# Three transformer blocks on one core: both heads' merges share TensorE's four quarter tiles, and five stages start or end in another order

## What was changed

- `merge` takes both heads at once. `both_heads` puts head 0 into the column half equal to the row half and head 1 into the opposite one, so that four successive calls name four different quarter tiles; head 1's result lies in PSUM with its partition halves swapped, and `grow` for steps 5 and 6 swaps them back (`flip`). The merge waits for both heads' sums (`U4_1`, `U5_1`) before its first matmul.
- Sliding-window attention: the last head pair's rotation (`sines(last)`) moves from before `value(1)` into the attention loop, at step 3 (DVE).
- First iteration of the recurrence: ACT loads its function table at the start of the iteration, and makes `h_high[1]` after the copies `T`; POOL makes `k_sum` ahead of `hidden_low`/`second_low`, and splits the late weight tile at iteration 4 and not 0.
- Differential attention: POOL splits the query weights before it makes the four bias tiles, and makes those one at a time between the tiles of the key weights.
- Memory attention: three of the four k tiles that `fill("c", 0, 4)` multiplied after the last head sum come before it.

```diff
-        def product(bank, col, lhs, rhs):
+        def product(bank, col, lhs, rhs, flip=0):
             for q in range(2):
                 for p in range(2):
-                    mm = pe.matmul(bank[hf(p), col + C * q:col + C * q + C], lhs(hf(p), q), rhs(hf(p), q), start=True, stop=True)
+                    mm = pe.matmul(bank[hf(p ^ flip), col + C * q:col + C * q + C], lhs(hf(p), q), rhs(hf(p), q), start=True, stop=True)
             return mm
+
+        def both_heads(into, col, lhs, rhs):
+
+            last = [None, None]
+            for q in range(2):
+                for p in range(2):
+                    for h in range(2):
+                        last[h] = pe.matmul(into[h][hf(p ^ h), col + C * q:col + C * q + C], lhs(hf(p), h, q), rhs(hf(p), h, q),
+                                            start=True, stop=True)
+            return last
...
-            p2.inc(product(PI[h], 0, lhs, u), f"U{s}_{h}")
-
-        def merge(i, h, m):
-            u = lambda r, q: R.U[i % 2][r, h, q, :]
+            p2.inc(product(PI[h], 0, lhs, u, flip=h if s > 4 else 0), f"U{s}_{h}")
+
+        def merge(i, m):
+            u = lambda r, h, q: R.U[i % 2][r, h, q, :]
             if m == 1:
-                a2.wait(pe, i, f"T_{h}")
-            d2.wait(pe, i, f"U{m + 3}_{h}")
-            product(PJ[h], 0, half_of(R.NM, h, m), u)
-            p2.inc(product(PJ[h], P, u, lambda r, q: eye[r, :]), f"Q{m}_{h}")
+                a2.wait(pe, i, "T_1")
+            d2.wait(pe, i, f"U{m + 3}_1")
+            both_heads(PJ, 0, halves_of(R.NM, m), u)
+            mm = both_heads(PJ, P, u, lambda r, h, q: eye[r, :])
+            for h in range(2):
+                p2.inc(mm[h], f"Q{m}_{h}")
...
@@ ACT, recurrence
+                if i == 0:
+                    act.preload_act_table_set("natural_log_exp_and_others")
...
-                if i == 0:
-                    act.preload_act_table_set("natural_log_exp_and_others")
-                    act.activation(R.h_high[1], R.a1h, ACT.Copy).then_inc(h_high, 1)
...
                     ev("T", h, R.TK[i % 2][:, h, :], 384)
+                if i == 0:
+                    act.activation(R.h_high[1], R.a1h, ACT.Copy).then_inc(h_high, 1)
...
@@ POOL, recurrence
+            if c == 0:
+                k_sum(j)
             if i == 0:
                 hidden_low(0)
                 second_low(1)
                 hidden_low(1)
-            if c == 0:
-                k_sum(j)
-            if i == 0:
+            if i == TT:
                 advance_tiles(tiles_of["rw_g1"][0:1])
...
@@ PE, projections
+            if seq[-1][0] == "c_q":
+                fill("c", 0, 3)
             small(len(seq))
             if seq[-1][0] == "c_q":
-                fill("c", 0, 4)
+                fill("c", 3, 4)
...
@@ POOL, differential attention
-        for h in range(4):
+        advance("a_q")
+        for h, t in enumerate(tiles_of["a_k"]):
+            advance_tiles([t])
             pool.tensor_scalar(B.biasA[:, h, :], B.dist, -SLOPE_A[h], None, ALU.mult).then_inc(bias_ready, 1)
-        advance("a_q", "a_k", "a_v")
+        advance("a_v")
...
@@ DVE, sliding-window attention
-            sines(last)
             value(1)
+            return lambda: sines(last)
...
+                if s == 3:
+                    last_sines()
```

More of the change, by code:

```diff
@@ L774, in scores, with halves_of @@
             p2.inc(mm, "A")
-        def product(bank, col, lhs, rhs):
+        def product(bank, col, lhs, rhs, flip=0):
             for q in range(2):
                 for p in range(2):
-                    mm = pe.matmul(bank[hf(p), col + C * q:col + C * q + C], lhs(hf(p), q), rhs(hf(p), q), start=True, stop=True)
+                    mm = pe.matmul(bank[hf(p ^ flip), col + C * q:col + C * q + C], lhs(hf(p), q), rhs(hf(p), q), start=True, stop=True)
             return mm
+        def both_heads(into, col, lhs, rhs):
[6 more added lines that the diff above has]
+            return last
         def half_of(buf, h, k):
             return lambda r, q: buf[r, h, k, C * q:C * q + C]
+        def halves_of(buf, k):
+            return lambda r, h, q: buf[r, h, k, C * q:C * q + C]
         def square(i, h, s):
@@ L947, in pe_rwkv @@
                 aux(i, 1)
-                for h in range(2):
-                    merge(i, h, 1)
+                merge(i, 1)
                 for h in range(2):
@@ L955, in pe_rwkv @@
             if off:
-                for h in range(2):
-                    merge(i, h, 2)
+                merge(i, 2)
                 for h in range(2):
@@ L2587, in attend, with attend_swa @@
                             dve.tensor_reduce(nm, mxc[:, a:a + 2], AX.X, ALU.max, negate=True).then_inc(AT_N, 1)
-        def attend_swa():
+        def attend_swa(last_sines):
             band = kview(kp_swa, 1, "band")
             for s in range(len(PAIRS) + 7):
+                if s == 3:
+                    last_sines()
                 if s < len(PAIRS):
@@ L2726, in _ @@
         dve.wait_ge(N_RS, 1)
-        swa_heads()
+        last_sines = swa_heads()
         move_values("swa_v", lambda f: M.v[:, :, f * P:(f + 1) * P])
-        attend_swa()
+        attend_swa(last_sines)
         add_x("swa_o", "ch0")
```

## What the kernel has to compute

```python
def wkv7_scan(r, w, k, v, a, bb, reverse):
    def step(state, inp):
        r_t, w_t, k_t, v_t, a_t, b_t = inp
        sa = jnp.einsum('bhvk,bhk->bhv', state, a_t)
        state = state * w_t[:, :, None, :] + sa[..., None] * b_t[:, :, None, :] + v_t[..., None] * k_t[:, :, None, :]
        y = jnp.einsum('bhvk,bhk->bhv', state, r_t)
        return state, y
...
q = rope_slice(rms_norm(q, q_gain), cos, sin, 0)      # sliding-window attention
k = rope_slice(rms_norm(k, k_gain), cos, sin, 0)
...
s = s - slopes[None, :, None, None, None] * dist[None, None, None]   # differential attention
...
cq = rms_norm_2(cq.reshape(b, t, C_HEADS, C_HEAD_DIM), c_q_norm[l])  # memory attention
```

## Where the time went without the edit

| | before |
|---|---|
| time, median of 3 runs | 2857.4 us (2849.94 to 2857.96) |
| profiled execution: its own time, its span | 2856.87 us, 2855.0 us |
| PE busy | 2743.1 us, 96% of the span |
| PEld, DVE, ACT, POOL busy | 2187.8, 1465.4, 1268.8, 1127.8 us |
| share of PE in the chain that ended last | 86% (DVE 9%, ACT 2%, issue 2%, POOL 1%) |
| `product`, L779 on PE | 7680 matmul records, 291.5 us busy |
| recurrence, first to last L779 | 794.6 to 1274.9 us |

### One profiled run, no edit

How to read it: one execution, slowest core, us unless ns; L and a number is a source line. 1 busy time by engine, 2 the same in 40 slices (tenths; PEclk the granted TensorE clock), 3 DMA queues, 4 the chain that set the end, 5 groups by cost and what they waited for, 6 DMA issues and landing times.

```text
span 2855.0 us, 54997 instructions
## 1 busy us (share of the span) xinstructions
PE 2743.1 (96%) x23332; PEld 2187.8 (77%) x23332; DVE 1465.4 (51%) x2561; ACT 1268.8 (44%) x2296; POOL 1127.8 (40%) x634
## 2 busy tenths in 40 slices
PE   7899999979999999999999999999999999999999
PEld 5568888857778888877888876577777777788887
DVE  7865886057757777753888303612222224344410
ACT  5664443233556555644444225534444454422221
POOL 4124444534543332314444454034333443544443
PEclk9999999999999999999999999999999999999999
DMA  5102332322300000012233232023221332333232
GB/s 164 49 31 90 95 96 90 95 96 82 102 23 6 7 8 7 6 46 71 92 96 94 88 99 66 23 89 98 75 75 52 96 96 74 96 96 96 88 95 77
DMA packets 63460, 208.88 MB, mean 73 GB/s; under 512 B 11248, under 2 KB 11504, under 8 KB 62832
## 3 DMA queue, kind: packets, MB, share of 16 engines
q1 hardware_dynamic: 60704, 193.10, 21.9%
q0 software_dynamic: 1936, 10.91, 1.1%
q10 hardware_dynamic: 576, 1.35, 0.1%
HBM read 199.95 MB, written 4.19 MB: 72 GB/s over the span
## 4 chain that ended last, share of the span: by engine, by line
PE 86%; DVE 9%; ACT 2%; issue 2%; POOL 1%; DMA 0%; SPq 0%; DVEq 0%; ACTq 0%
PE banks L1658 21%; PE banks L1660 21%; PE banks L1659 21%; PE banks L779 9%; PE banks L1800 1%; DVE low L539 1%; PE banks L830 1%; DVE arena L2641 1%; PE banks L772 1%; PE banks L856 1%; PE banks L1776 1%; PE banks L1695 1%; PE banks L861 1%; PE banks L872 1%; PE banks L1848 1%
## 5 line engine op out<-in xcount | busy, mean ns | idle before, releaser
L312 POOL TENSOR_TENSOR low<-arena,high 128x1024 fp32r<-128x1024 f32 (+1 forms) x376 | 876.7, 2332 | 1328.8 <-ACT high L303 1328.7
L1658 PE MATMUL banks<-high,high 128*128 128x512 f32 (+1 forms) x2752 | 1093.4, 397 | 40.9 <-POOL low L312 24.1
L1660 PE MATMUL banks<-high,low 128*128 128x512 f32 (+1 forms) x2752 | 1082.3, 393 | 0.0
L1659 PE MATMUL banks<-low,high 128*128 128x512 f32 (+1 forms) x2752 | 1082.3, 393 | 0.0
L303 ACT ACTIVATE high<-arena 128x1024 fp32r<-128x1024 f32 (+1 forms) x376 | 381.9, 1016 | 800.9 <-PE banks L1660 799.5
L1658 PEld LDWEIGHTS banks<-high,high 128*128 128x128 f32 x2752 | 519.9, 189 | 171.6 <-POOL low L312 18.0
L1660 PEld LDWEIGHTS banks<-high,low 128*128 128x128 f32 x2752 | 519.9, 189 | 120.7
L1659 PEld LDWEIGHTS banks<-low,high 128*128 128x128 f32 x2752 | 520.2, 189 | 118.6 <-issue 1.9
L779 PE MATMUL banks<-arena 64*64 64x64 f32 x7680 | 291.5, 222 | 9.7 <-DVE arena L1544 3.4
L779 PEld LDWEIGHTS banks<-arena 64*64 64x64 f32 x7680 | 251.2, 135 | 58.1 <-issue 23.8
L2538 DVE TENSOR_TENSOR arena<-banks,arena 128x512 f32<-128x512 f32 x48 | 33.1, 691 | 425.1 <-PE banks L1660 423.9
(11 more groups left out here) (292 smaller groups left out, 2915.9 us busy)
## 6 DMA issues: line engine op xcount, KB each, us to landing
arena<-weights SPq DMA_DIRECT2D x302, 512.0 KB, 3.5
arena<-weights SPq DMA_DIRECT2D x48, 448.0 KB, 3.2
arena<-weights SPq DMA_DIRECT2D x28, 256.0 KB, 2.6
arena<-tables POOLq DMA_DIRECT2D x5, 448.0 KB, 3.6
arena<-x_t SPq DMA_DIRECT2D x4, 512.0 KB, 5.8
x_spill<-arena POOLq DMA_DIRECT2D x1, 2048.0 KB, 9.3
arena<-small_weights POOLq DMA_DIRECT2D x16, 128.0 KB, 2.6
arena<-x_spill POOLq DMA_DIRECT2D x1, 2048.0 KB, 9.3
```

The lines of the kernel that those rows point to most:

```text
L312: pool.tensor_tensor(lo[:, 0:n], ring[w % RING][:, 0:n], hi[:, 0:n].bitcast(F32), ALU.subtract).then_inc(w_low, 1)
L1658: pe.matmul(dst, hi[:, c], x[0], start=kt == 0, stop=False)
L1659: pe.matmul(dst, hi[:, c], x[1], start=False, stop=False)
L1660: mm = pe.matmul(dst, lo[:, c], x[0], start=False, stop=kt == kts_of[t] - 1)
```

## On the chip

New time over old: 0.9951, so close to no change.

The change took 2837.48 us (2834.51 to 2841.87) against 2854.55 us (2849.94 to 2857.96) of the kernel before: ratio 0.9951, interval 0.9938 to 0.9963. Measured again it took 2834.76 us against 2850.91 us, ratio 0.9943 (0.9931 to 0.9955). So it is faster by 0.5 to 0.6%, 14 to 16 us.

What follows compares the result with a forecast made beforehand. The prediction took PE to bound the kernel nearly everywhere. Edges winning 12.6 us, less 3 us for the merges, made about 10 us and 2848 us; possible small merge wins put the forecast at 2846 us, range 2830 to 2857 us.

Steps and rivals of the forecast that it cites:

- edges that win 12.6 us: Waits of PE given back: value copy 4 us, first iteration 3.5, query weights 3.0, last head sum 2.1; together 12.6 us.
- merges that lose 3 us: Recurrence: the second grow comes 0.05 us later, 64 times, because both heads end together at 0.53 us; 3 us lost.
- The merge itself: Recurrence: on four quarter tiles a merge of both heads falls from 0.93 to about 0.53 us, 26 us of PE time.
- hardly any of it reaches the end time: Recurrence: of the merges' 26 us of PE time hardly any shows, as the second grow waits for ACT's second copy.
- the sign of what is left: Recurrence: the merges' net effect on the end time was forecast as a loss, 0.05 us 64 times, 3 us.
- "0.85 us for the two" copies: Recurrence, after a merge: ACT copies head 0 and then head 1, taken as 0.85 us for the two.
- the strongest case against the change: Recurrence: each merge starts 0.25 us later, waiting for head 1's sum on busy DVE; 64 cost 16 us, giving 2864 us.
- the value copy ahead of the sliding-window attention: Before sliding-window attention: the copy no longer stands behind the last rotation, winning most of a 5.5 us wait, say 4.
- the first iteration of the recurrence: Waits of 2.6 and 1.4 us hang on the table load and POOL's late sum; 3.5 of these 4.0 us won.
- the query weights split ahead of the biases: Differential attention: splitting the query weights before the biases ends a PE wait of 3.0 us.
- The three k tiles pulled ahead of the last head sum: Memory attention: the fill ahead of the last head sum covers a PE wait of 2.1 us.
- the likeliest case: Whole kernel: 2846 us, a little under the summed 2848 us since the merges may win a little in places.

## Review

### Why the prediction was right on the whole and wrong on the merges

The prediction gave 2846 us, 11 us less than before, from edges that win 12.6 us and merges that lose 3 us. The change took 2837.5 and 2834.8 us, 14 to 16 us less by the ratios. The main cause is the edges, that is, the stages whose start or end was put in another order: PE's waits of 5.5 us ahead of the sliding-window attention, 4.0 us in the recurrence's first iteration and 3.0 us at the differential attention's projections became 1.0 us, nothing and nothing. With the edges alone the kernel took 2837.3 us against 2851.8 us, ratio 0.9942, as much as the whole change; with the merges alone it took 2849.0 us, ratio 0.9989. The five edges were measured together; their single shares are read from the traces.

- **The merge itself was foreseen.** 32 records in about 0.53 us in place of 0.93 us: measured 0.48 us from the first issue to the last (0.70 us with the pipeline's depth). PE's busy time from 811 to 1260 us, nearly the whole recurrence, fell from 439.6 to 407.9 us.
- **That hardly any of it reaches the end time was right too, and for the reason given:** ACT's copies stand behind each merge. PE's saved time came back as a wait of 31.5 us for ACT, 64 times 0.49 us. The Trainium skill, page "TensorEngine Tiling (Array Packing)", section "PSUM Bottleneck", says that tiling speeds up TensorE but not the copy out of PSUM, which may become the bottleneck after a fourfold speedup; the trace agrees, at a speedup of about two, with the 31.5 us.
- **The step that failed is the sign of what is left:** the prediction had each merge's second copy end 0.05 us later, 3 us lost in all, because the "0.85 us for the two" copies was taken as ACT's own time. But 0.85 us contained a gap in which the second copy waited for head 1's merge. When both heads end together the copies take 0.66 us, so the second copy ends 0.17 us earlier (1.41 in place of 1.58 us after the merge's start). A plain iteration became 0.185 us shorter, which makes 5.7 us in 31 iterations, and not longer. The loss on the other side, a merge that waits for head 1's sum on DVE, is real but small: the merges' weight loads stood for it 3.6 us in all, 19 times in 64 merges, at most 0.5 us. So the strongest case against the change, each merge 0.25 us later by this wait, 16 us in all, did not come.
- **Joint order and quarter tiles are one move in two halves.** With both heads at once on the two old quarter tiles the kernel took 2850.2 us, 13 us more than the change and 13 us more than the edges without any new merge: ending both heads together moves the first copy from 0.75 to 1.08 us after the merge's start, and only the faster product pays for it.
- **The merges' 5.7 us did not arrive whole.** Alone they gave 3 us; on top of the edges nothing to 3 us by the medians, nothing or a small loss by the ratios. In the traces of the change (two executions) and of the merges alone, PE ran at its lower level once in the middle of the recurrence (granted clock 0.52 from 1002.5 to 1013 us in the first), which made the iterations there 2.7 to 3.9 us longer; the traces of the kernel before, of the edges alone and of both heads on two quarter tiles have no such place.
- **Why the clock fell there stays open.** In the 15 to 17 us before these three falls PE was busy 89 to 92% of the time, with no wait over 0.5 us; from 984 to 1001 us in the kernel before and with the edges alone it was busy 99%. The Trainium skill, page "TensorE: Matmul & The Clock Gate", Part 1, says that a clock gate sets the array's clock by how busy PE has been recently; by that rule PE's smaller busy time would be the reason. These busy shares fit it, but no run here shows it. With six extra products behind each merge, which fill PE's waits and which nobody reads, the kernel took 2832.7 us against 2834.8 us, and its one fall in the recurrence stood behind a wait of 1.7 us; the difference is too small to settle it. The clock also fell where the merges have no part: right behind the recurrence in the kernel before (0.57 from 1280 to 1292 us) and in one execution of the change (0.61 from 1267 to 1280 us), but not in the other, and between these two the stretch from there to the differential attention's first scores differs by 4.4 us.
- **Three edges were undersized, in good part by the clock.** For the value copy ahead of the sliding-window attention 4 us were expected and 5.3 us came; for the first iteration of the recurrence 3.5 and 4.5 us (17.90 to 13.37 us); for the query weights split ahead of the biases 3.0 and 4.5 us. The waits were priced at most at their own length, 4.5, 4.0 and 3.0 us of them removed; but behind each of these waits (5.5, 2.6 and 3.0 us) PE had run on at the lower level, 1.2 GHz in place of 2.4, with a mean clock of 0.59, 0.51 and 0.51 over stretches of 3.4 to 6.5 us. Without the waits the stretches right behind these places ran at 1.00. In the sliding-window attention the lower level still came once later on in one execution of the change and not at all in the other, so that what this edge gains differs from execution to execution.
- **One edge gave nothing.** The three k tiles pulled ahead of the last head sum were to cover its wait of 2.1 us, and did; but they had stood behind the head sum and covered the DVE step that follows it. PE now waits 1.6 us there, and the lead over the kernel before is 16.3 us ahead of this place and 16.4 us behind it. The step that failed was to count a covered wait as won without asking what the filler had covered before.
- **The miss on the merges and those on the three edges have the same sign**, and only the 2.1 us of the head sum that did not come go the other way, so that the time came out 8.5 us under the likeliest case. The three times of before that the prediction started from had a median of 2857.4 us; over more runs it is 2851.8 us (2849.5 to 2858.6), so part of that distance is in the starting point and not in the change.

### What to carry to other kernels

When work is made faster ahead of copies on another engine, read from the timeline whether those copies are busy throughout or hold a gap: a pair of copies in 0.85 us was 0.66 us of work, and the gap was the only thing to win. Filler that is moved to cover one wait uncovers another; look at what it hid where it stood. Price a wait of PE at its length plus the slow stretch that the granted clock shows behind it. Judge a change of this size by ratios over many runs, and compare the granted clock of two traces stage by stage before a difference between them is put down to an edit.

### What the runs showed of the hardware

Four quarter tiles in turn took 15 ns per 64 x 64 record (32 records in 0.48 us) and two 29 ns. Three waits of PE, of 2.6, 3.0 and 5.5 us, were followed by stretches at a granted clock of 0.51 to 0.59, and taking the waits away gained 0.5 to 1.5 us each beyond the wait. Unexpected was that a kernel whose PE has less to do can run at a lower mean clock: over their runs 0.988 to 0.992 with the merges alone, 0.990 to 0.994 before, 0.994 to 0.995 with the edges alone. Which places fall to the lower level also differs between executions of one kernel: right behind the recurrence the change ran at 0.61 in one execution and at 1.00 in the other.
